# Low halves of the weight panels: from two engines to one

## The edit

VectorE does the low half of every panel, in the order of the panels, at the places of its program where it did its own share. GpSimd keeps one product, xo_g, in this part. The two counting semaphores become one.

```diff
-FIRST = 16
-FIRST_POOL = [0, 2, 4, 6, 7, 10, 12, 13, 14]
-POOL_LOW = FIRST_POOL + [i for i, (kind, chunk, part) in enumerate(ORDER) if i >= FIRST and part == 0]
-DVE_LOW = [i for i in range(PANELS) if i not in POOL_LOW]
...
         def panel_split(e, i):
 
-            if i in POOL_LOW:
-                e.wait_ge(panel_low_pool, POOL_LOW.index(i) + 1)
-            else:
-                e.wait_ge(panel_low_dve, DVE_LOW.index(i) + 1)
+            e.wait_ge(panel_low, i + 1)
...
             def panels_low(first, last):
 
                 for i in range(first, last):
-                    if i in DVE_LOW:
-                        dve.wait_ge(panel_high, i + 1)
-                        hi, lo = panel(i)
-                        tt(lo, raw(i), hi.bitcast(f32), ALU.subtract).then_inc(panel_low_dve, 1)
+                    dve.wait_ge(panel_high, i + 1)
+                    hi, lo = panel(i)
+                    tt(lo, raw(i), hi.bitcast(f32), ALU.subtract).then_inc(panel_low, 1)
...
-            for i in POOL_LOW:
-                if i == FIRST_POOL[5]:
-
-                    pool.wait_ge(att_scaled, 2)
-                    pool.wait_ge(tail_rows_in, 48)
-                    tt(xo_g[:], xo[:], ffn_row[:], ALU.mult).then_inc(xo_gained, 1)
-                pool.wait_ge(panel_high, i + 1)
-                hi, lo = panel(i)
-                tt(lo, raw(i), hi.bitcast(f32), ALU.subtract).then_inc(panel_low_pool, 1)
+            pool.wait_ge(att_scaled, 2)
+            pool.wait_ge(tail_rows_in, 48)
+            tt(xo_g[:], xo[:], ffn_row[:], ALU.mult).then_inc(xo_gained, 1)
```

More of the change, by code:

```diff
@@ L117, in block_kernel @@
         mix_in, tail_rows_in, last_in, out_stored = (sem(n) for n in ("mix_in", "tail_rows_in", "last_in", "out_stored"))
-        panel_high, panel_low_dve, panel_low_pool, panel_used = (sem(n) for n in (
-            "panel_high", "panel_low_dve", "panel_low_pool", "panel_used"))
+        panel_high, panel_low, panel_used = (sem(n) for n in ("panel_high", "panel_low", "panel_used"))
         x_high, x_split, uf_high, uf_split, sq_done, sq_added, sq_mm, u_mm, rb_step, rb_done, rn_done = (
```

## The program it belongs to

```python
x = x + rms_norm(mixed @ w_out[l], g_post_mix[l])
h = rms_norm(x, g_pre_ffn[l])
gate, up = jnp.split(h @ w_gate_up[l], 2, axis=-1)      # w_gate_up: 1024 x 5632
x = x + rms_norm((jax.nn.silu(gate) * up) @ w_down[l], g_post_ffn[l])   # w_down: 2816 x 1024
```

## Baseline

| | |
|---|---|
| time, median of 3 runs | 396.12 us (395.6 to 396.84) |
| the profiled execution: its time | 395.13 us |
| its span (slowest core, 7) | 393.3 us; cores 390.4 to 393.3 us |
| busy TensorE / VectorE / ScalarE / GpSimd | 90% / 73% / 49% / 51% |
| VectorE splits of 128x1024 into split_a | 20, mean 1.826 us |
| GpSimd splits of 128x1024 into split_a | 12, mean 2.764 us |
| the chain that ended last | TensorE 62%, VectorE 23% |

### Its profile

The page is one execution under the profiler, slowest core; times in us unless marked ns, Lnnn a source line. Parts: engine busy times, 40 slices in busy tenths (PEclk is TensorE's granted clock), DMA queues, the critical chain, the costliest instruction groups (busy, mean ns, idle before and its releaser), DMA issues.

```text
span 393.3 us, 5106 instructions; the slowest of 8 cores (390.4 to 393.3 us)
## 1 busy us (share of the span) xinstructions
PE 355.8 (90%) x1868; PEld 307.6 (78%) x1868; DVE 285.4 (73%) x378; ACT 192.3 (49%) x300; POOL 198.8 (51%) x212
## 2 busy tenths in 40 slices
PE   5798998999669999999999999786599999999993
PEld 4585997997559979878999888665388888888882
DVE  5696999499999668574211156869868888888863
ACT  6685645110105653735111237764478566666632
POOL 5899999992233611443000103487345566666660
PEclk9988898999978799999999999898698888888897
DMA  7995200002611400753000574476549999999921
GB/s 189 247 286 169 102 2 0 2 2 63 207 55 54 160 2 24 202 205 105 3 2 0 170 268 152 167 252 222 157 162 252 333 328 310 327 321 333 317 48 54
DMA packets 18414, 61.51 MB, mean 156 GB/s; under 512 B 2120, under 2 KB 4168, under 8 KB 18132
## 3 DMA queue, kind: packets, MB, share of 16 engines
q1 hardware_dynamic: 18388, 61.18, 49.5%
HBM read 60.62 MB, written 0.55 MB: 156 GB/s over the span
## 4 chain that ended last, share of the span: by engine, by line
PE 62%; DVE 23%; DMA 5%; issue 3%; SPq 3%; ACT 2%; DVEq 0%; ACTq 0%
PE ps L1325 18%; PE ps L1326 17%; PE ps L1327 17%; DMA qw_raw<-w_q 5%; DVE zz L887 4%; DVE tm L749 3%; PE ps L1517 2%; PE ps L1504 2%; SPq L378 2%; DVE mb L749 1%; DVE hn L749 1%; DVE zz L749 1%; DVE slot_lo L749 1%; DVE tm L832 1%; DVE hn L1126 1%
## 5 line engine op out<-in xcount | busy, mean ns | idle before, releaser
L1176 POOL TENSOR_TENSOR split_a<-panel_raw,split_a 128x1024 fp32r<-128x1024 f32 x12 | 33.1, 2764 | 45.1 <-ACT split_a L601 45.1
L1176 POOL TENSOR_TENSOR k_lo<-kf,k_hi 128x512 fp32r<-128x512 f32 (+2 forms) x11 | 14.2, 1295 | 81.8 <-ACT k_hi L511 81.8
L1325 PE MATMUL ps<-op_hi,kw_hi 128*128 128x512 f32 (+2 forms) x96 | 38.0, 395 | 5.4 <-DVE kf L749 3.6
L1325 PE MATMUL ps<-slot_hi,op_hi 128*128 128x384 f32 (+1 forms) x120 | 41.3, 344 | 0.0
L1326 PE MATMUL ps<-slot_lo,op_hi 128*128 128x384 f32 (+1 forms) x120 | 40.7, 339 | 0.0
L1327 PE MATMUL ps<-slot_hi,op_lo 128*128 128x384 f32 (+1 forms) x120 | 40.6, 339 | 0.0
L749 DVE TENSOR_TENSOR split_a<-panel_raw,split_a 128x1024 fp32r<-128x1024 f32 x20 | 36.4, 1826 | 4.8 <-ACT split_a L601 4.6
L1326 PE MATMUL ps<-op_lo,kw_hi 128*128 128x512 f32 (+2 forms) x96 | 36.4, 379 | 0.0
L1327 PE MATMUL ps<-op_hi,kw_lo 128*128 128x512 f32 (+2 forms) x96 | 36.4, 379 | 0.0
L601 ACT ACTIVATE split_a<-panel_raw 128x1024 fp32r<-128x1024 f32 x32 | 32.6, 1051 | 0.0
L838 DVE SCALAR_TENSOR_TENSOR vs<-ps,rn,vs 128x384 fp32r<-128x384 f32 x14 | 8.6, 616 | 29.1 <-ACT vs L487 29.0
(11 more groups left out here) (312 smaller groups left out, 1068.5 us busy)
## 6 DMA issues: line engine op xcount, KB each, us to landing
panel_raw<-w_panels SPq DMA_DIRECT2D x56, 512.0 KB, 6.1
raw_h<-w_panels SPq DMA_DIRECT2D x9, 512.0 KB, 6.1
raw_e<-w_panels SPq DMA_DIRECT2D x9, 512.0 KB, 6.3
xt<-x_t SPq DMA_DIRECT2D x8, 512.0 KB, 11.7
kw_raw<-w_k SPq DMA_DIRECT2D x6, 512.0 KB, 3.8
fb<-cum_scratch SPq DMA_DIRECT2D x6, 512.0 KB, 5.2
slot_raw<-w_vd SPq DMA_DIRECT2D x1, 1560.0 KB, 23.6
qw_raw<-w_q SPq DMA_DIRECT2D x1, 1536.0 KB, 20.7
```

What stands on the lines that cost most here:

```text
L1176: return pool.tensor_tensor(out, a, b, op)
L1325: pe.matmul(out, w_hi, x_hi, start=first, stop=False)
```

## Measured

The edit hardly moved the run time (-0.27%).

The changed kernel takes 395.15 us (median of 12 runs, 394.56 to 395.79) against 396.3 us for the kernel before (12 runs). The ratio is 0.9973, 95% interval 0.9964 to 0.9982: faster by 1.15 us. The forecast was 391.9 us, in a range from 389.3 to 394.6.

What follows compares the result with a forecast made beforehand. TensorE was taken to bound the loop, VectorE's chain the part ahead. Savings of 5.6 us less 1.9, near zero for panels 6, 7 and 10, plus 0.5 for the clock, summed to 4.2: 396.1 - 4.2 = 391.9 us, range 389.3 to 394.6.

Steps and rivals of the forecast that it cites:

- The three contended 128x512 steps of hn: VectorE's norm ahead of gate/up: without GpSimd's overlapping split each step takes about 0.7 us, 5.6 us saved.
- The loop keeps TensorE's pace: Feed-forward loop: VectorE's six low halves and two small steps make 8.2 us a chunk, under TensorE's 9.7; nothing given back.
- Panels 6, 7 and 10 ahead of the norm: Ahead of the post-mix norm: 3.6 us more on VectorE, offset by shrinking splits of panels 9 and 11; near zero, ±1 us.
- A shorter pause may bring the clock up sooner: Ahead of the loop: a shorter TensorE pause may raise its clock sooner, worth an estimated 0.5 us.
- Three more low halves ahead of the second h_lo: VectorE does panels 12, 13 and 14 first: 3.6 us, less 1.7 us idle time, so 1.9 us paid.
- The other side: Loop: VectorE's splits stay at 1.83 us, 11.9 us a chunk against 9.7; 409 us. Slower by over 0.3%: chance 0.04.

## Afterwards

### Why the prediction was wrong

The main cause of the small result: VectorE took over the low halves of GpSimd in its program's old order, and so two small results that TensorE waits for came behind panels that it needed only later. One is mx_lo, the low half of the last activations of the output projection; the other is the second h_lo, the low half of the second half of the normed activations that go into gate/up. TensorE paused 4.11 us for mx_lo (behind panels 6, 7 and 8) and 2.98 us for the second h_lo (behind panels 12 to 15), on every core, and ran at half clock for some us behind the first, and on six of eight cores behind the second. These pauses ate what the end of contention gave. With nothing but mx_lo moved ahead of panels 7 and 8 the median span of the cores at a mean clock of 0.94 or more was 383.6 us instead of 388.4. The stretch from the first transposes for the output projection (of yn) to the middle of gate/up chunk 1 (its third panel, 14) took 40.7 us instead of 44.9.

Point by point:

- *The three contended 128x512 steps of hn (VectorE's norm ahead of gate/up) shrink to about 0.7 us each, 5.6 us saved.* Right: 2.13, 2.85 and 2.71 us became 0.69, 0.68 and 0.75.
- *The loop keeps TensorE's pace, with six low halves of 1.21 us.* Right for the time of one (mean 1.219 us) and for the pace where the loop's clock is 0.81: on core 7 from the third panel of gate/up chunk 1 to the first step of the final norm 95.8 us before, 95.5 after, at a mean clock of 0.83 in both. (The six low halves and the two small steps add up to 8.1 us a chunk, not 8.2, which changes nothing.) Too simple elsewhere. In later runs the clock in the loop was 1.00 on most cores, and there the span with only the loop's low halves given to VectorE was 387.9 us instead of 389.4 (medians over the cores at a mean clock of 0.94 or more).
- *Panels 6, 7 and 10 ahead of the norm cost 3.6 us, the shrinking splits of panels 9 and 11 give as much back: near zero.* This is the step that failed. The sum was made for VectorE's arrival at the norm. There it looks nearly right by luck: xu, the first step of the norm, began at 269.92 us against 268.75, a loss of 1.2 us. But the attention part ahead of it had ended 2.2 us sooner, which the sum did not have; from there to xu VectorE took 11.8 us instead of 8.4. And mx_lo stands in the middle. TensorE, never waiting for it before, sat 4.11 us, and the three panels ahead of it did not take 3 x 1.21 us but 5.6, as the product left on GpSimd, xo_g, stretched one of them to 3.39 us. The output product ended 4.8 us later than before.
- *A shorter pause may bring the clock up sooner, 0.5 us.* Right at the pause that it meant, and too small: ahead of gate/up the pause fell from 4.99 to 1.41 us, and the first six matmuls behind it took 1.5 us instead of 2.7. But the two new pauses, which the sum lacks, took the clock down elsewhere. With the first of them filled by useless matmuls the 18 matmuls of the product's end took 4.45 us instead of 6.0 on the median core and 7.15 on core 7, although their data came no sooner.
- *Three more low halves ahead of the second h_lo, less the 1.7 us that stood idle, cost 1.9 us.* The size for VectorE was near: of the 2.7 us by which TensorE began the first gate/up product earlier, 1.1 us were left when the second h_lo was there, so 1.6 were paid. The step missed TensorE: before, it was never idle at this point, as it came there only when h_lo did; now it waited 2.98 us and ran at half clock for about 3 us more, and gate/up chunk 1 began 0.5 us later than before. With the second h_lo moved ahead of panels 13 to 15 the pause was gone and the same stretch fell from 44.9 to 41.1 us.
- *The other side: low halves that stay at 1.83 us.* It did not come; transfers and ScalarE left VectorE's splits at 1.22 us.

Where the measured 1.15 us come from stays open. In the later runs, on cores at a mean clock of 0.94 or more, giving VectorE only the loop's low halves shortened the span by 1.5 us and the whole change by 1.1, so there the gain seems to be the loop's. At the first measurement, with the loop's clock at 0.81 for most of the time, the two profiled executions take the same time, and their stretches ahead of the loop are equal too (45.3 us, median of the cores). Their loops cannot be set against each other on all cores, as the clock differed: on cores 0 to 3 it averaged 0.87 before and 0.83 after.

### What to carry to other kernels

When work moves to an in-order engine, it is not enough to add up that engine's time to the next milestone: list what every other engine waits for inside that stretch, and put those small results ahead of bulk work that only has to be done some time. Here one small instruction moved past two bulk ones was worth 4.8 us on cores at a mean clock of 0.94 or more, four times the whole change. Price a pause of TensorE with the matmuls behind it as well: behind the 4.11 us the half clock cost another 1.5 us on the median core and 2.7 on core 7. And look at what remains on the engine that is called idle: one product left on GpSimd cost VectorE 2.2 us, ahead of the result that TensorE was waiting for.

### What the runs showed of the hardware

- The clock granted in the same loop differed between runs and chips: 0.81 on all cores of the changed kernel's first profile but for short stretches, 1.00 on most cores in the experiments. At 0.81 TensorE had no idle time in the loop. At 1.00 it waited late in it: on the slowest cores of two such runs it was busy 12.6 to 13.6 of 15 us. The panels came no faster for it: 318 to 330 GB/s a core there, 327 at 0.81, the DMA share 0.99 to 1.01 in both. Where the clock was 1.00, time won ahead of the loop was partly lost in it: a stretch of 38.6 us instead of 40.7 ended at the same 383.6 us. The Trainium skill ("TensorE: Matmul & The Clock Gate", section "Seeing it yourself") tells of a current limiter that holds dense matmuls on many cores at 13/16 of the full clock. The 0.81 agrees; the loops at 1.00, with all eight cores at work, do not.
- A split of 128x1024 on VectorE lost up to 2.2 us to one GpSimd product (3.39 against 1.21 us).
- The same pause did not cost the same clock everywhere: behind pauses of 4.11 or 4.12 us the same 18 matmuls took 5.7 to 7.3 us over the eight cores, against 4.45 with the pause filled.
